# Output projection and queries of blocks 1 to 3 as plain fp32 products in a decoder layer with expert retrieval

**Profile.** The page is one execution under the profiler, slowest core; times in us unless marked ns, Lnnn a source line. Parts: engine busy times, 40 slices in busy tenths (PEclk is TensorE's granted clock), DMA queues, the critical chain, the costliest instruction groups (busy, mean ns, idle before and its releaser), DMA issues.

```text
span 1856.6 us, 18801 instructions
## 1 busy us (share of the span) xinstructions
PE 1540.1 (83%) x4844; PEld 872.2 (47%) x4844; DVE 1252.2 (67%) x2840; ACT 688.4 (37%) x1842; POOL 880.7 (47%) x618
## 2 busy tenths in 40 slices
PE   5999999978889898788888888777778777777777
PEld 4876888866344464455444443233223322323332
DVE  5168964246787757776676776677776667777666
ACT  3334333333667424333333333333333333333333
POOL 3442444423344566555555455555555554445552
PEclk9999999989999998999999999999999999999999
DMA  3221222278989898899999999999999999999998
GB/s 122 91 80 51 96 91 91 91 249 340 413 340 362 322 371 324 341 379 375 362 364 363 369 370 414 422 421 420 422 414 417 422 421 414 409 408 421 422 421 361
DMA packets 94137, 602.62 MB, mean 325 GB/s; under 512 B 10352, under 2 KB 12784, under 8 KB 28528
## 3 DMA queue, kind: packets, MB, share of 16 engines
q0 software_dynamic: 73728, 536.90, 71.2%
q1 hardware_dynamic: 20336, 64.88, 10.1%
HBM read 599.65 MB, written 2.10 MB: 324 GB/s over the span
## 4 chain that ended last, share of the span: by engine, by line
DMA 20%; PE 19%; DVE 13%; issue 11%; POOL 3%; ACT 2%; DVEq 0%; POOLq 0%
DMA arena<-in_uv,eidx 20%; PE banks L725 14%; DVE arena L1423 6%; POOL arena L1066 2%; PE banks L486 2%; PE banks L487 1%; PE banks L488 1%; POOL wq_lo L1077 1%; ACT ireg L977 1%; ACT kiT L972 1%; DVE kiT L1386 1%; DVE ireg L1383 1%; DVE ireg L1379 1%; DVE topi L1349 0%; DVE ireg L1350 0%
## 5 line engine op out<-in xcount | busy, mean ns | idle before, releaser
L725 PE MATMUL banks<-arena,ireg 128*128 128x512 f32 x2048 | 980.2, 628 | 252.2 <-ACT ireg L977 251.6
L1066 POOL DMA_INDIRECT arena<-in_uv,eidx x512 | 639.4, 1249 | 601.1 <-PE banks L725 453.0
L725 PEld LDWEIGHTS banks<-arena,ireg 128*128 128x128 f32 x2048 | 393.4, 199 | 809.7 <-issue 461.0
L1423 DVE CUSTOM_DVE_ANT_0 arena<-arena,tokmaj 128x1024 f32<-128x1024 f32 x384 | 483.7, 1280 | 262.0 <-DMA arena<-in_uv,eidx 260.8
L969 ACT ACTIVATE kiT<-kiT 128x2 f32<-128x2 f32 (+1 forms) x258 | 52.4, 203 | 848.9 <-DVE kiT L1423 848.7
L1009 POOL TENSOR_TENSOR w_lo<-arena,w_hi 128x1024 fp32r<-128x1024 f32 x61 | 149.3, 2448 | 234.5 <-ACT w_hi L753 234.5
L1423 DVE CUSTOM_DVE_ANT_0 arena<-arena,xn 128x1024 f32<-128x1024 f32 x128 | 168.3, 1344 | 52.1 <-DMA arena<-in_uv,eidx 51.9
L977 ACT ACTIVATE ireg<-cst,kiT 128x128 f32<-128x128 f32 x512 | 175.9, 390 | 0.4 <-ACT kiT L972 0.2
L753 ACT ACTIVATE w_hi<-arena 128x1024 fp32r<-128x1024 f32 x61 | 64.7, 1060 | 175.3 <-DMA arena<-in_w_units 175.3
L486 PE MATMUL banks<-x_hi,w_hi 128*128 128x512 f32 x328 | 128.7, 392 | 0.0
L488 PE MATMUL banks<-x_hi,w_lo 128*128 128x512 f32 x328 | 127.7, 389 | 0.0
(11 more groups left out here) (191 smaller groups left out, 1625.9 us busy)
## 6 DMA issues: line engine op xcount, KB each, us to landing
arena<-in_w_units SPq DMA_DIRECT2D x105, 512.0 KB, 3.5
arena<-in_uv,eidx POOLq DMA_INDIRECT x512, 11.6
arena<-in_x SPq DMA_DIRECT2D x4, 512.0 KB, 6.7
arena<-in_x SPq DMA_DIRECT2D x1, 2048.0 KB, 12.2
out_h<-arena SPq DMA_DIRECT2D x1, 1536.0 KB, 5.3
vreg<-in_keys_t SPq DMA_DIRECT2D x8, 128.0 KB, 9.7
arena<-in_rows SPq DMA_DIRECT2D x1, 512.0 KB, 13.1
kreg<-in_rows SPq DMA_DIRECT2D x1, 512.0 KB, 10.3
```

The source lines that it names most:

```text
L725: ins = pe.matmul(banks[:, 4 + 2 * pair + s, :], diag[:, k % DIAGS, :], slots[:, slot(k), D + s * 512:D + (s + 1) * 512], start=(k == 0), ...
L1066: pool.indirect_dma_start(slots[:, slot(k), :], None, uv, bass.IndirectOffsetOnAxis(eidx[:, i % 2, k:k + 1], 0)).then_inc(row_in[slot(k)], 16)
L1423: dve.tensor_tensor_reduce(out=slots[:, slot(k), 0:D], in0=slots[:, slot(k), 0:D], in1=token, scale=1.0, scalar=0.0, op0=ALU.mult, op1=ALU ...
```

**Timings so far.**

| what | value |
|---|---|
| time, median of 3 runs | 1863.33 us (1859.61 to 1863.41) |
| the profiled execution | 1858.36 us, its span 1856.6 us |
| mean granted TensorE clock | 0.959 of full |
| busy | TensorE 1540.1 us, VectorE 1252.2, ScalarE 688.4, Pool 880.7 |
| chain that ended last | gathers 20%, PE L725 14%, DVE L1423 6% |
| Pool's subtraction for the query weights (L1077) | 16 of 2767 ns, 44.3 us; idle before them 85.8 us |
| ScalarE's rounding for the query weights (L915), stretch of the queries | 16 of 1041 ns |
| HBM read | 599.65 MB |

**Task.**

```python
def reference(x, ...):                       # x (1, 512, 1024) fp32
    xn = rms_norm(h, norm1_g)
    proj = xn @ w_in                         # short convolution, attention, gates
    ...
    merged = sigmoid(ga) * y_a + sigmoid(gb) * y_b
    h = h + merged @ w_o                     # output projection, 1024 x 1024
    hn = rms_norm(h, norm2_g)
    h = h + peer_layer(hn, ...)

def block(xc):                               # 128 tokens, of peer_layer
    q = (xc @ peer_wq).reshape(128, 8, 2, 128)          # queries of 8 heads
    s1 = einsum('thd,hnd->thn', q[:, :, 0], peer_k1)    # key scores
    s2 = einsum('thd,hnd->thn', q[:, :, 1], peer_k2)
    ...                                      # top 16 pairs of keys -> eidx
    g = softmax(top_s)
    act = gelu(einsum('td,thkd->thk', xc, peer_u[eidx]))
    return einsum('thk,thkd->td', g * act, peer_v[eidx])
```

**Change tried.** Output projection and queries of blocks 1 to 3 are single fp32 products of the unsplit operands. Their 24 weight units come through four slots in the region that held the high parts of the activations (xreg), in one stream. The splits of merged blocks, norm and weights for them by ScalarE and Pool go. The rest of the kernel, block 0 with it, stays.

```diff
-U_OUT2 = U_QUERY + 2 * PH
-U_QUERY2 = U_OUT2 + 8
+SLOTS = 4
+V_QUERY = 8
-OUT_SPLITS = {G_OUT - 1: (0, 1), G_OUT: (2, 3), G_OUT + 2: (4, 5), G_OUT + 3: (6, 7)}
...
+        stream = part("xreg").rearrange("p (s e) -> p s e", s=SLOTS)
...
+            def fetch_stream(v):
+                if v >= SLOTS:
+                    sp.wait_ge(st_used, v - SLOTS + 1)
+                sp.dma_start(stream[:, v % SLOTS, :], w_units[U_OUT + v]).then_inc(st_in[v % SLOTS], 16)
...
+            for v in range(SLOTS):
+                fetch_stream(v)
             sp.wait_ge(s_done, UNITS)
-            fetch2(U_OUT, U_OUT2)
-            fetch2(U_OUT + 1, U_OUT2 + 1)
             sp.dma_start(g2row, rows[0:D].partition_broadcast(P)).then_inc(g2again_in, 16)
             sp.wait_ge(o_done, UNITS)
...
+            fetch_keys(0)
+            fetch_keys(1)
+            for v in range(SLOTS, V_QUERY + SLOTS):
+                fetch_stream(v)
+            for h in range(PH):
                 for a in range(2):
-                    sp.wait_ge(w_used, 2 * r + (U_QUERY2 + 2 * h + a - 1))
-                    fetch2(2 * r + (U_QUERY + 2 * h + a), U_QUERY2 + a)
+                    if h < PH - 2:
+                        fetch_stream(V_QUERY + SLOTS + 2 * h + a)
+                if 2 <= h + 1 < PH:
+                    sp.wait_ge(k_done, PH + 2 * h)
+                    fetch_keys(h + 1)
...
+            def stream_unit(v, trips):                      # TensorE
+                pe.wait_ge(st_in[v % SLOTS], trips + 16 * (v // SLOTS + 1))
+                return stream[:, v % SLOTS, :]
...
                     if g == G_OUT:
-                        pe.wait_ge(m_ready, NT - 1)
                         pe.wait_ge(o_used, UNITS)
-                    for q in range(2 * (g - G_OUT), 2 * (g - G_OUT) + 2):
-                        out_unit(U_OUT2 + q, q % 4, [1, 2, 3], ([0, 1, 2], [3, 6, 7])[q // 4])
+                    for v in range(2 * (g - G_OUT), 2 * (g - G_OUT) + 2):
+                        s, q = divmod(v, 4)
+                        w = stream_unit(v, 0).rearrange("p (c n) -> p c n", c=2)
+                        for b in range(1, NT):
+                            for c in range(2):
+                                k = 2 * q + c
+                                ins = pe.matmul(banks[:, ([0, 1, 2], [3, 6, 7])[s][b - 1], :], mixed[:, k, b * P:(b + 1) * P], w[:, c, :],
+                                                start=(k == 0), stop=(k == KC - 1))
+                        ins.then_inc(st_used, 1)
...
                 if isinstance(r, int) and h + a == 0:
-                    pe.wait_ge(x_ready, 4 * NT - 2)
-                pe.wait_ge(w_ready, 2 * r + lo_parts(U_QUERY2 + 2 * h + a))
+                    pe.wait_ge(n_out, 4 * NT)
+                w = stream_unit(V_QUERY + 2 * h + a, 8 * r).rearrange("p (k c) -> p k c", k=KC)
                 pe.wait_ge(q_out, 2 * r + (2 * PH + 2 * h + a - 1))
-                wh, wl = unit_parts(U_QUERY2 + a, KC)
                 for k in range(KC):
-                    ins = split_product(banks[:, a, 0:SB], (wh[:, k, :], wl[:, k, :]), (x_hi[:, k, P:], hn_lo[:, k, P:]),
-                                        k == 0, k == KC - 1)
-                ins.then_inc(w_used, 1)
+                    ins = pe.matmul(banks[:, a, 0:SB], w[:, k, :], hn_full[:, k, P:], start=(k == 0), stop=(k == KC - 1))
+                ins.then_inc(st_used, 1)
...
-                        if I_QUERY <= i < I_QUERY + PH and q in (1, 2):      # Pool
-                            u = U_QUERY2 + 2 * (i - I_QUERY) + q - 1
-                            pool.wait_ge(w_split, 2 * r + splits(u))
-                            full, (hi, lo) = query_slots[q - 1]
-                            pool.tensor_tensor(lo, full, hi.bitcast(F32), ALU.subtract).then_inc(w_ready, 1)
```

More of the change, by code:

```diff
@@ L145, in build @@
         hn_full = part("qreg").rearrange("p (k t) -> p k t", k=KC)
-        hn_lo = rounded("hn_lo", "qreg", 0, KC * SEQ).rearrange("p (k t) -> p k t", k=KC)
         xn0 = sb("xn0", D)[:]
@@ L188, in hn_block @@
             return hn0 if b == 0 else hn_full[:, :, b * P:(b + 1) * P]
[L190 to L196, removed]
         def unit_slot(name, where, col):
@@ L201, in unit_slot @@
             return full, (rounded(name + "_hi", where, col + UNIT, UNIT), rounded(name + "_lo", where, col, UNIT))
-        out_slots = [unit_slot(f"wo{s}", ("qreg", "big")[s // 2], SIDE0 * (s // 2) + 2 * UNIT * (s % 2)) for s in range(4)]
-        query_slots = [unit_slot(f"wq{s}", "mreg", 2 * UNIT * s) for s in range(2)]
+        stream = part("xreg").rearrange("p (s e) -> p s e", s=SLOTS)
         out0_slots = [unit_slot(f"wo_first{s}", "big", 2 * UNIT * s) for s in range(4)]
@@ L210, in slot_of @@
                 return out0_slots[u - U_OUT - WSLOTS]
[L211 to L214, removed]
+            s = u % WSLOTS
+            return w_full[:, s, :], (w_hi[:, s, :], w_lo[:, s, :])
         UP = SEQ + CONV_K - 1
@@ L294, in build @@
         wo0_in = [sem(f"wo0_in{s}") for s in range(4)]
-        wo2_in = [sem(f"wo2_in{s}") for s in range(4)]
-        wq2_in = [sem(f"wq2_in{s}") for s in range(2)]
+        st_in = [sem(f"st_in{s}") for s in range(SLOTS)]
+        st_used = sem("st_used")
         g2again_in = sem("g2again_in")
@@ L300, in build @@
         m_ready0 = [sem(f"m_ready0{t}") for t in range(2)]
-        m_ready = sem("m_ready")
         n_sq = sem("n_sq")
@@ L433, in _, with fetch_keys @@
+            def fetch_keys(h):
+                src = keys_t[2 * h:2 * h + 2].rearrange("j p n -> p j n")
+                sp.dma_start(key_sb[:, h % 2, :].rearrange("p (j n) -> p j n", j=2), src).then_inc(key2_in[h % 2], 16)
+            for v in range(SLOTS):
+                fetch_stream(v)
             sp.wait_ge(s_done, UNITS)
-            fetch2(U_OUT, U_OUT2)
-            fetch2(U_OUT + 1, U_OUT2 + 1)
             sp.dma_start(g2row, rows[0:D].partition_broadcast(P)).then_inc(g2again_in, 16)
@@ L437, in _ @@
             sp.wait_ge(o_done, UNITS)
[L438 to L448, removed]
-                for a in range(2):
-                    sp.wait_ge(w_used, 2 * r + (U_QUERY2 + 2 * h + a - 1))
-                    fetch2(2 * r + (U_QUERY + 2 * h + a), U_QUERY2 + a)
-                if not (isinstance(r, int) and r + h == PH - 1):
-                    sp.wait_ge(k_done, 2 * r + (PH + 2 * h))
-                    fetch_keys(r + (h + 1), (h + 1) % 2)
@@ L457, in _ @@
[L457 to L460, removed]
+            fetch_keys(0)
[3 more added lines that the diff above has]
+            for h in range(PH):
+                for a in range(2):
+                    if h < PH - 2:
[3 more added lines that the diff above has]
+                    fetch_keys(h + 1)
@@ L630, in out_unit @@
                 else:
-                    pe.wait_ge(w_ready, lo_parts(u))
+                    pe.wait_ge(w_ready, u + 1)
                 wh, wl = unit_parts(u, 2)
@@ L906, in _ @@
                     act.activation(gprob[:, 0, :], best, ACT.Exp, bias=gstat[:, 0:1], accum_out=gstat[:, 1:2]).then_inc(r_exp, 1)
[L909 to L915, removed]
             def side(g):
@@ L930, in side @@
                         att_exp(n, probs_side[:, n % 4, :])
[L931 to L935, removed]
                 if g == G_ADD + 1:
@@ L941, in side @@
                     root(NT + 4, 0, NT - 1)
-                if g == G_NORM + 1:
-                    split_norm(range(1, NT), hn_block)
             def side_query_out(r, h, a):
-                act.wait_ge(w_used, 2 * r + (U_QUERY2 + 2 * h + a + 1))
+                if isinstance(r, int) and h + a == 0:
+                    act.wait_ge(xn_ready, NT)
+                act.wait_ge(st_used, 2 * r + (V_QUERY + 2 * h + a + 1))
                 act.wait_ge(k_done, 2 * r + (PH + 2 * h + a - 1))
@@ L988, in experts @@
                                 side_query_out(r, h, q - 1)
-                            if q in (0, 1):
-                                split_weights2(r, U_QUERY2 + q, wq2_in[q], h)
             for_all_iterations(act, experts)
@@ L1005, in rest_of_weights @@
             def rest_of_weights(t, u):
-                pool.wait_ge(w_split, t + splits(u))
+                pool.wait_ge(w_split, t + u + 1)
                 full, (hi, lo) = slot_of(u)
@@ L1014, in rest_of_weight_loop @@
                         rest_of_weights(tt * WSLOTS, first + s)
[L1016 to L1027, removed]
             for u in range(WSLOTS):
@@ L1041, in side @@
             def side(g):
[L1042 to L1048, removed]
                 if g == G_GAIN:
@@ L1259, in rest_of_weights @@
             def rest_of_weights(u):
-                dve.wait_ge(w_split, splits(u))
+                dve.wait_ge(w_split, u + 1)
                 full, (hi, lo) = slot_of(u)
@@ L1317, in side @@
                     s = g - G_ADD
-                    dve.wait_ge(w_used, U_OUT2 + 4 * (s + 1))
+                    dve.wait_ge(st_used, 4 * (s + 1))
```

**Effect.** Change in run time: -2.3%.

The changed kernel takes 1817.52 us (median of 4 runs, 1816.9 to 1825.51) against 1861.63 us (1859.61 to 1863.41): ratio 0.9772, 95% interval 0.9749 to 0.9795, so faster by some 44 us.

A forecast was written before the change was run, and what follows sets the result against it. The prediction took the gathers' ring and Pool's in-order queue as the bound. Queries -34, output projection +10, norm -6 and attention -3 summed to -33 us, giving 1830 us, range 1812 to 1852.

The forecast's parts named there:

- The splits of the query units let the gathers' ring run dry; a query iteration goes from 48.2 to 44 us: Query iterations: without Pool's waits the gathers no longer run dry, 48.2 to 44 us each, 8 x 4.2 = 34 us saved.
- this floor: Query iteration: about 43 us of DMA, from 16 gathers in 40 us and 1.1 MB of weights and keys.
- Pool's in-order queue is the limit, 85.8 us of waiting and 44.3 us of subtraction: Query iterations: Pool issues the gathers, and 130 us of waiting for ScalarE and subtracting leave its queue.
- the queue's story: Query iterations: Pool's waits and subtractions hold up the gathers it issues, so their ring runs dry; 130 us go.
- TensorE pays about 1 us a query unit and has room for it: Query units go from 4.2 to 5.3 us; an iteration needs about 40 us of TensorE against about 43 of DMA.
- The output projection costs 10 us: Output projection's iteration: 48 products go from 0.64 to 0.88 us each, about 10 us more, on the path.
- the rounded product: Output projection before the change: three rounded products at about 0.21 us each, 0.64 together, against 0.88 for the plain one.
- the norm's iteration: Iteration behind the output projection (52 us, DMA partly empty): the splits of ScalarE and Pool go, 6 us saved.
- The three attention iterations gain 3 us: Attention iterations: each loses a split of the merged block, 3 us saved together.

**Why the prediction was right, and where a step missed.**

Predicted were 1830 us, with 1812 to 1852 as the range; measured were 1817.5 us.

- **Main cause of the outcome.** The change takes ScalarE's and Pool's half of the splits out of the eight query iterations. With that load alone put back (copy, wait and subtraction, the products left plain) the kernel took 1857.5 us, so 40 of the 44 us are that load. Pool's subtraction put back alone gave 1844.8 us, 27 of the 40. It is costly because VectorE makes no progress while Pool subtracts: a pair of VectorE's comparisons of 0.76 us took 3.57 us beside it, and with VectorE given 2.4 us of work of its own each time and no subtraction on Pool, the kernel took 1845.2 us. The wait put back alone brought 4 us, the copy none; some 9 us appeared only with all three together, and how is open.
- **"The splits of the query units let the gathers' ring run dry; a query iteration goes from 48.2 to 44 us": right in direction and near in size.** It went to 42.8 us, and the stretch of eight iterations became 41.3 us shorter and not 34. The iteration now goes nearly at the pace of the DMA engines: 16 gathers and the weights and keys are about 17.96 MB, which at the 420 GB/s seen behind this stretch is 42.8 us. The prediction had this floor at 43 and put 44. With half of the query products left out the seven iterations stayed at 42.8 us, which fits such a floor. The 360 and 422 GB/s on which the step rested are all that the DMA engines moved, weights and keys too, and not the gathers alone.
- **"Pool's in-order queue is the limit, 85.8 us of waiting and 44.3 us of subtraction": this step missed, as the time was not Pool's to lose.** Pool's subtraction alone cost 27 us though Pool had idle time enough for it (159 us of waiting for freed slots in the changed kernel), and the same 27 us came when VectorE was held and Pool subtracted nothing. So most of the price went through VectorE, a term that the prediction didn't have. The trace of the kernel before had the sign of it: dot products of 1438 ns in this stretch, which take 1225 ns without the subtractions. The 85.8 us of waiting were no measure of a price: a wait without the subtraction took 1821.7 us, 4 us more, but it held only 30.9 us of waiting, so the price of the full wait by itself is not shown. What is left of the queue's story is where both stand together: there Pool waited 7.06 us, subtracted, and the DMA engines fell to 29 GB/s for 4 us. That the forecast still fell in its range owes to this: the 44 us of an iteration came from the DMA engines' floor and not from the 130 us of Pool's queue.
- **"TensorE pays about 1 us a query unit and has room for it": right.** A unit takes 5.2 us, 4.2 before. With half of each unit's products left out, the kernel took 1811.3 us, so 41 us of TensorE's work are worth 6.
- **"The output projection costs 10 us": mis-sized.** The plain product was put nearly right, at 0.88 us (12 took 10.3 us, 0.86 each). The term that was off was the rounded product, taken as 0.21 us, which no row or run shows; the 36 of a piece took 8.6 us, 0.24 each. Four pieces cost 4 x 1.7 = 6.8 us. Together with the norm's iteration the stretch grew by 1.9 us, where +10 and -6 had been forecast; so by difference the splits that went there gave back 4.9 us, which no run isolated.
- **"The three attention iterations gain 3 us": they gained 5.6.** All of it lies in the second and third (50.9 to 48.1 us and 47.9 to 45.1). That the splits of the merged blocks made this was only argued, and no run isolated it.
- **Not foreseen:** the stretch from the start to the end of iteration 0 (VectorE's add of its sum) grew by 4.7 us. Of this, 3.4 us had come before the first gather (433.05 against 429.67), and they are scatter between executions: in kernels whose code up to there is that of the changed kernel the first gather started between 429.7 and 433.1. The 1.4 us behind the first gather stood in the kernel with only ScalarE's copy back as well (56.4 us from the first gather to the add, 54.9 before). The four weight units that are now fetched at 434 us may be the cause; no run tried it.

**What to carry to other kernels.**

Before work is put on an engine that has idle time, ask what its instructions keep other engines from doing. Sixteen subtractions on Pool, which had idle time enough for them, cost 27 us, since they stopped VectorE. Compare the mean duration of the same instruction with and without a neighbour: 1438 against 1225 ns pointed to the cause here, while 85.8 us of waiting did not. Put back each part of a removed load alone, as the parts may cost more together (40 us) than apart (31), and look in the trace whether the part came back in its old size: the wait did not. And price the products as they are: three rounded products with a split took 0.72 us of TensorE where one plain product takes 0.86, and the split on the other engines cost more than that.

**What the runs showed of the hardware.**

- A Pool subtraction of 128x1024 fp32 that took 2.35 us stopped VectorE's casts and comparisons: casts of 188 ns took 1960 ns in the mean. Where it started 0.13 us behind the start of a dot product it took 3.29 us, 0.9 more, and the next dot product took 3.36 us instead of 1.22 and ended 1.1 us behind it, as if each had waited for the other to end.
- Plain fp32 products of 512 columns took 0.86 us each (12 in 10.3 us), and three rounded ones 0.72 us (36 in 8.6 us): the split saves a sixth of TensorE's time, at a granted clock of 1.00 in both.
- A share of 1.0 of the DMA engines is not one speed: 1.03 came with 403 GB/s where the queue that fetches weights and keys had 5.4% of the engines' time, and 1.02 with 425 GB/s where it had 0.3%, as two windows of the changed kernel show. That the mixture makes the difference is argued from these two alone.

```profile
944.00:948.00 4.00, 4.00 (x17) 2.57 (x16) 2.16 (x5) 0.45 (x3) 2.20 (x2) 1.00 1.02 425
...
956.00:960.00 4.00, 4.00 (x16) 2.09 (x15) 1.70 (x3) 1.41 (x6) 2.04 (x2) 1.00 1.03 403
```
